# A differential output projection: chunk 0 with the heads' high parts first, and VectorE's split of the third chunk placed later

### Which function is being tuned?

```
def diff_mixer(h, w_q, lam_vec, subln_g, w_out, k, v, lam_init):
    ...
        p = masked_softmax(s, mask[None, None, None])
        a = p[:, :, 0] - lam * p[:, :, 1]
        return jnp.einsum('bhqk,bkhd->bqhd', a.astype(v.dtype), v)
    ...
    o = rmsnorm(o, subln_g) * (1.0 - lam_init)
    return o.reshape(B, S, DIFF_V_W) @ w_out

# in reference(), for the second layer
            x = x + diff_mixer(h, diff_w_q[j], diff_lambda[j], diff_subln_g[j], diff_w_out[j],
                               k_sh, v_sh, lam_init)
        h = rmsnorm(x, ffn_norm_g[l])
        x = x + conv_glu_ffn(h, ffn_w_in[l], ffn_conv_w[l], ffn_conv_b[l], ffn_w_out[l])
```

### What was edited?

In chunk 0 (which only this projection sends through `out_project`) the eight products with the heads' high part now stand ahead of the four with the low part, for each token tile, and the wait for the low part stands between them in the first tile. On VectorE, the low part of C_DO+2 is no longer made right behind that of C_DO+1: its two halves now stand behind the scaling of head pairs 2 and 3.

```
+            def out_first(s0, h_hi, h_lo, h_waits, per_chunk, t):
+
+                if t == 0:
+                    pe_.wait_ge(sem["oT_hi"], h_waits + per_chunk)
+                    wait_chunk(s0)
+                for k in range(2):
+                    for n in range(2):
+                        cs = slice(k * D + n * 512, k * D + n * 512 + 512)
+                        mm(psA[:, 2 * t + n, :], h_hi[:, k, t * P:(t + 1) * P], wo0_hi[:, cs], start=k == 0, stop=False)
+                        mm(psA[:, 2 * t + n, :], h_hi[:, k, t * P:(t + 1) * P], wo0_lo[:, cs], start=False, stop=False)
+                if t == 0:
+                    pe_.wait_ge(sem["oT_lo"], h_waits + per_chunk)
+                for k in range(2):
+                    for n in range(2):
+                        cs = slice(k * D + n * 512, k * D + n * 512 + 512)
+                        last = mm(psA[:, 2 * t + n, :], h_lo[:, k, t * P:(t + 1) * P], wo0_hi[:, cs], start=False, stop=False)
+                if t == TT - 1:
+                    last.then_inc(sem["in_used"], 1)
+
             def out_project(s0, h_hi, h_lo, h_waits, per_chunk, n_norm, mid=None, chunks=range(4)):
 
                 for c in chunks:
+                    if c == 0:
+                        for t in range(TT):
+                            out_first(s0, h_hi, h_lo, h_waits, per_chunk, t)
+                            if t == 0 and mid is not None:
+                                mid(c)
+                        continue
...
             heads_lo(0)
             out_heads(ND - 1)
             split(C_DO + 1)
-            split(C_DO + 2)
             heads_lo(1)
             heads_rstd(dve, 4, 4, "sub1_step", "sub1_rstd")
             scale_heads(dve, 2, "sub1_scaled")
+            split(C_DO + 2, (0,))
             scale_heads(dve, 3, "sub1_scaled")
+            split(C_DO + 2, (1,))
```

### Where does the old version spend its time?

The page is one execution under the profiler, slowest core; times in us unless marked ns, Lnnn a source line. Parts: engine busy times, 40 slices in busy tenths (PEclk is TensorE's granted clock), DMA queues, the critical chain, the costliest instruction groups (busy, mean ns, idle before and its releaser), DMA issues.

```text
span 650.8 us, 10765 instructions
## 1 busy us (share of the span) xinstructions
PE 631.5 (97%) x3614; PEld 528.4 (81%) x3614; DVE 535.0 (82%) x969; ACT 416.1 (64%) x809; POOL 26.4 (4%) x78
## 2 busy tenths in 40 slices
PE   8999999999999999999999999979999999999995
PEld 7998766678888888888887888757988888888894
DVE  4588688967999888888888556788899888888897
ACT  6554577847766666666667464674966666666665
POOL 2100020000000000000012000050000000000000
PEclk9999999999999999999999999989999999999998
DMA  8768050034455555555525545404446555555531
GB/s 290 258 244 302 6 195 2 0 131 163 156 201 194 194 194 193 195 194 194 186 74 194 205 172 179 157 2 173 181 174 225 186 186 188 186 186 183 187 115 65
DMA packets 21441, 109.12 MB, mean 168 GB/s; under 512 B 2592, under 2 KB 2976, under 8 KB 12448
## 3 DMA queue, kind: packets, MB, share of 16 engines
q1 hardware_dynamic: 21120, 108.48, 45.8%
q10 hardware_dynamic: 288, 0.22, 0.1%
HBM read 107.64 MB, written 1.05 MB: 167 GB/s over the span
## 4 chain that ended last, share of the span: by engine, by line
PE 83%; DVE 12%; ACT 2%; issue 1%; DMA 1%; SPq 0%; DVEq 0%; ACTq 0%
PE psU L621 19%; PE psA L436 13%; PE psA L437 13%; PE psA L438 13%; PE psU L626 10%; DVE stat L1975 2%; DVE arena L2001 1%; DVE win_lo L1602 1%; PE psU L846 1%; PE psU L831 1%; DVE arena L1719 1%; DMA stage<-in_w_ffn_in 1%; PE psU L447 1%; PE psA L808 1%; ACT win_hi L1222 1%
## 5 line engine op out<-in xcount | busy, mean ns | idle before, releaser
L621 PE MATMUL psU<-hA,win_hi 128*128 128x512 f32 x608 | 190.8, 395 | 0.0
L626 PEld LDWEIGHTS psU<-hA,win_lo 128*128 128x128 f32 x608 | 114.2, 188 | 26.6
L626 PE MATMUL psU<-hA,win_lo 128*128 128x256 f32 x608 | 119.4, 278 | 0.0
L1693 DVE TENSOR_TENSOR win_lo<-stage,win_hi 128x1024 fp32r<-128x1024 f32 x86 | 104.9, 1221 | 0.5 <-ACT win_hi L1222 0.5
L1222 ACT ACTIVATE win_hi<-stage 128x1024 fp32r<-128x1024 f32 x89 | 93.4, 1051 | 8.3 <-PE psA L438 5.6
L621 PEld LDWEIGHTS psU<-hA,win_hi 128*128 128x128 f32 x608 | 95.2, 189 | 2.8
L1719 DVE SCALAR_TENSOR_TENSOR arena<-arena,prm 128x255 f32<-128x255 f32 (+1 forms) x168 | 77.3, 481 | 3.7 <-ACT arena L1234 0.7
L1602 DVE TENSOR_TENSOR win_lo<-stage,win_hi 128x1024 fp32r<-128x1024 f32 (+3 forms) x53 | 59.3, 1156 | 14.1 <-ACT win_hi L1150 14.0
L436 PE MATMUL psA<-wout_hi,act_hi 128*128 128x512 f32 x168 | 66.0, 393 | 0.6 <-DVE act_lo L1758 0.3
L437 PE MATMUL psA<-wout_lo,act_hi 128*128 128x512 f32 x168 | 65.5, 390 | 0.0
L438 PE MATMUL psA<-wout_hi,act_lo 128*128 128x512 f32 x168 | 65.4, 389 | 0.0
(11 more groups left out here) (289 smaller groups left out, 1107.5 us busy)
## 6 DMA issues: line engine op xcount, KB each, us to landing
stage<-in_w_ffn_in SPq DMA_DIRECT2D x44, 1024.0 KB, 5.5
stage_out<-in_w_ffn_out SPq DMA_DIRECT2D x44, 516.0 KB, 3.5
stage<-in_w_kv SPq DMA_DIRECT2D x8, 1024.0 KB, 4.9
stage<-in_w_group SPq DMA_DIRECT2D x4, 1024.0 KB, 7.4
stage<-in_w_dq SPq DMA_DIRECT2D x4, 1024.0 KB, 4.9
stage<-in_w_dout SPq DMA_DIRECT2D x4, 1024.0 KB, 4.8
stage<-in_w_nsa_out SPq DMA_DIRECT2D x3, 1024.0 KB, 4.8
stage<-in_w_phi SPq DMA_DIRECT2D x2, 1024.0 KB, 5.9
```

The source lines that it names most:

```text
L621: mm(o, win_hi[:, slot, cs], hA[:, k, :, :].rearrange("p a q -> p (a q)"), start=k == 0, stop=False)
L626: last = mm(o[:, 0:S], win_lo[:, slot, cs], hA_hi[:, k2, :], start=False, stop=k2 == KT - 1)
L1693: last = dve.tensor_tensor(win_lo[:, slot, cs], stage[:, slot, cs], win_hi[:, slot, cs].bitcast(F32), sub)
```

### What were the times without the change?

| what | value |
|---|---|
| median of three runs | 654.54 us (653.5 to 654.6) |
| the profiled execution | 652.61 us |
| its span | 650.8 us |
| TensorE (PE) busy | 631.5 us, 97% of the span |
| VectorE (DVE) busy | 535.0 us, 82% |
| ScalarE (ACT) busy | 416.1 us, 64% |
| PE busy between 437.20 and 455.50 us | 18.19 of 18.30 us, granted clock 1.00 |
| granted clock from 430 to 437 us | 0.76 |
| w_ffn_in loads of 1 MB issued from 425 to 475 us | 4, median 4.8 us from issue to landing |

### What was predicted before the run?

TensorE's instruction stream was taken to set the time; its early lead is lost waiting for the chain behind the late feed-forward load, and nothing recovers it: +2.2 us on 654.54 gives 656.7 us, range 655.3 to 658.4.

### What happened to the run time?

New time over old: 1.0061, so slower.

The change made the kernel slower: 657.90 us against 653.89 us, both medians of 18 runs that ran side by side, a ratio of 1.0061 with a 95% interval of 1.0049 to 1.0074, or 4.0 us. The profiled execution took 658.29 us with a span of 656.5 us.

What follows compares the result with a forecast made beforehand.

Steps and rivals of the forecast that it cites:

- which wait would end last: Ahead of chunk 3: its start needs the last head pair's low part, behind the late feed-forward load, ending at about 457.7 us.
- The load: First feed-forward weight chunk: issued 5.1 us later, lands in 4.8 us, data at 452.4 us, 3.4 us later than before.
- The gap on TensorE: Ahead of chunk 3: TensorE idles some 3.3 us and starts chunk 3 2.2 us later than before.
- a lead of 1.0 to 1.1 us into chunk 3: Chunks 0 to 2: TensorE runs 1.0 to 1.1 us ahead, coming to chunk 3 at about 454.4 us instead of 455.55.
- forecast mechanism: Chunk 3 on TensorE: the later split delays the feed-forward load and the chain behind it, so chunk 3 starts 2.2 us later.
- The way to a smaller loss or a gain: First feed-forward load lands in about 3 us, TensorE loses only 0.4 us, about 653.9 us; chance of over 0.2% faster 0.05.

### Why was the prediction right on the direction and short on the size?

The forecast was 656.7 us, 2.2 us slower, with a range of 655.3 to 658.4 us; 657.90 us was measured, 4.0 us slower. The upper end of the range lies 3.9 us above the 654.54 us that the forecast started from, so a loss of 4.0 us is at the very edge of what was allowed for; that the time itself lies inside is owed in part to the kernel before, which measured 653.89 us over 18 runs.

**The main cause.** VectorE now makes the low part of the third chunk's weights (C_DO+2) behind the scaling of head pairs 2 and 3. That frees the staging slot at 449.34 us instead of 442.5, and the first weight chunk of the feed-forward can only then be loaded: its load is issued at 449.36 us instead of 442.55 and copied by ScalarE at 454.43 instead of 449.05. ScalarE and VectorE treat that chunk ahead of the projection's last chunk, so chunk 3 and the last head pair wait for data that they don't use, and TensorE stands idle for 3.38 us. With the changed kernel left as it is, but the last projection chunk and head pair put ahead of that feed-forward chunk, the time was 652.03 us, ratio 0.9983 (0.9964 to 1.0002) to the kernel before, and the gap was gone. With the later split alone, and TensorE in its old order, it was 658.53 us, ratio 1.0086 (1.0067 to 1.0105). With TensorE's new order alone it was 653.46 us, ratio 1.0010 (0.9997 to 1.0024).

**Right: which wait would end last.** The prediction went from the moved split over the slot, the load and the program order to chunk 3. Each link is in the trace. It gave 5.35 us from the feed-forward chunk's first copy to the end of the last head pair's low part, and 5.25 us (454.43 to 459.68) was measured. The load took 5.1 us from issue to copy, for 4.8 taken. The gap on TensorE was 3.38 us, for 3.3 forecast, but this agreement is partly luck: both of its ends came about 2.0 us later than forecast (chunk 2's end at 456.4 us for 454.4, the last low part at 459.7 for 457.7).

**Missed: the clock behind the gap.** The sum had each product of chunk 3 at its full-clock time. In the trace the granted clock is 0.50 (1.2 GHz) right behind the idle stretch of 3.38 us, and the first six products take 2.70 us; at full clock, in the kernel before, they took 1.36. With the later split alone the clock fell four products later, and the stretch from chunk 3's first product to the transposes of x took 4.32 us for 2.72 before. With 15 products whose result is not used put into the gap of the changed kernel, the granted clock stayed at 1.00 and that stretch took 2.74 us instead of 4.18, so the term is 1.4 us in the profiled pair; by the ratios it is about 1.0 us (1.0045 with the gap filled against 1.0061 without, the intervals overlap). The Trainium skill, page "TensorE: Matmul & The Clock Gate", Part 1, has a clock gate with an idle state of 1.2 GHz and a busy state of 2.4 GHz, set by how busy TensorE has been recently; the granted clocks of 0.50 behind the idle stretch and 1.00 with the gap filled agree with it.

**Missed in this execution: a lead of 1.0 to 1.1 us into chunk 3.** The prediction let TensorE run ahead from chunk 0 on the heads' high part through chunk 2. Counted from the start of head pair 0's low part (436.40 us before, 436.89 after; nothing ahead of it differs between the two kernels), chunk 0 did start 0.8 us earlier, and that low part was no wait. But in the profiled execution the next transpose waited 1.28 us for GpSimd's scaling of head pair 1 (441.19 us instead of 440.09), chunk 1 started at 444.44 instead of 443.29, and the low part of head pair 1 and all that VectorE does behind it came later than forecast. So the third chunk's split ended at 449.34 us and not at the 447.6 that was forecast (1.3 us later, counted from head pair 0), and TensorE ended chunk 2 about 0.2 us later than before, counted in the same way, instead of 1.1 earlier. In two other executions with TensorE's new order and the later split the wait for GpSimd did not occur, and the lead was there: chunk 2 ended 17.93 us behind the start of head pair 0's low part with the last projection chunk put ahead of the feed-forward chunk, and 18.09 us with the gap filled, against 19.15 us in the kernel before, so 1.1 to 1.2 us early.

**How the loss adds up.** At head pair 0's low part the profiled execution of after was already 0.49 us behind (436.89 against 436.40 us), which is not the change. At chunk 3 it was 4.23 us behind, and at the first transposes of x behind it 5.69 us (463.96 against 458.27). From there to the end nothing is added and nothing won back (656.5 against 650.8), as the prediction had it. Of the 5.2 us since head pair 0, 3.7 us had built up by the start of chunk 3 and 1.5 us came at the low clock behind it. The filled gap splits the 3.7 us: there, without the wait for GpSimd, chunk 3 started 21.49 us behind head pair 0's low part, 2.3 us later than before (19.15), which is the forecast's 2.2 us; the changed kernel's trace, with that wait, has 22.89 us, 1.4 us more. So the profiled pair is 2.3 us of forecast mechanism, 1.4 us with the wait for GpSimd and 1.5 us of clock. This is worked out from single traces. An estimate for other executions of the changed kernel from the same numbers is 3.8 us without the wait and 5.2 with it; the median loss of 4.0 us lies between, and how many executions had the wait is not known.

**The way to a smaller loss or a gain** that the prediction named was a load that lands in about 3 us. It took 5.1 us from issue to copy.

### What carries over to other kernels?

A split, copy or cast that "only" makes a chunk's low part also frees a buffer, and its real deadline is that of the next load into that buffer, not that of the products that read its result. Before such a step is moved, follow the slot: which load it lets go, who waits for that load, and what stands behind that waiter in its engine's program order. Where an engine's queue puts work whose data are late ahead of work whose data are there, swapping the two is the cheap cure (here from 1.0061 to 0.9983 times the time of the kernel before), and a gap on TensorE is to be priced with the slow products behind it.

### What did the hardware show that was not expected?

GpSimd and VectorE held each other up, in both directions, on instructions that share no data. The timeline of GpSimd in the kernel before, and then after the change, for the last step of the reciprocal square root (L282, 4 elements in each partition) and the scaling of head pair 1 (L320):

```profile
436.71 0.20 POOL L282 TENSOR_TENSOR stat<-stat 128x4 f32<-128x4 f32 x1
437.00 1.04 POOL L320 TENSOR_TENSOR tokB<-tokB,stat 128x512 f32<-128x512 f32 x1
```

```profile
438.08 1.09 POOL L282 TENSOR_TENSOR stat<-stat 128x4 f32<-128x4 f32 x1
439.25 1.89 POOL L320 TENSOR_TENSOR tokB<-tokB,stat 128x512 f32<-128x512 f32 x1
```

After the change these two started while VectorE was in its subtractions of 128x1024 from two SBUF inputs (437.88 to 440.23 us), and took 0.89 and 0.85 us longer. Where GpSimd's scaling had started ahead of VectorE's two subtractions, GpSimd took its usual time (1.04 to 1.05 us) and the two subtractions took longer: 2.76 us in the kernel with the split moved alone and in the one with chunk 3 put forward, and 2.73 with the gap filled, against 2.35 for such a pair elsewhere. In the kernel before, four of them took 5.13 us, for 4.7 at that pace. The Trainium skill, page "SBUF — State Buffer", section "SBUF: two separate sides", has a rule for this: one port pair is shared by the two engines as an exclusive lock between a GpSimd instruction that reads SBUF and a VectorE instruction with two SBUF inputs; the one that starts first holds it for the whole instruction, and the other one fully blocks. The traces agree: GpSimd's step of 4 elements, started at 438.08 us, ended at 439.17, when the first of the two subtractions (1.2 us each from 437.88) was over.

Which of the two came first went with TensorE's clock. In the two profiled executions with a granted clock of 1.00 from 430 to 437 us (the changed kernel, and TensorE's new order alone) VectorE came first and TensorE then waited 1.28 and 1.23 us for GpSimd; in the other four (the kernel before, the split moved alone, chunk 3 put forward, the gap filled) the clock was 0.76 there, GpSimd's scaling started before VectorE's subtractions, and TensorE did not wait for it. That the clock decided the order is read from six traces and was not tested. A single pair of traces can thus show a wait that other executions of the same kernels may not have.
